# First-layer norm parameters by memset, tables behind x, a split final scaling, and unread products in two TensorE waits

## The diff under test

The first layer's norm rows and columns are written by memset instead of being loaded; only the other two columns of `ln_col` are still loaded, behind a semaphore of their own. ScalarE runs one activation with no use for its output ahead of the loop. GpSimd issues the loads of the tables and the router's weights after x has landed. In each layer TensorE runs four products that nobody reads after the router's first half and four after the fold. In the final scaling VectorE multiplies tile 0, GpSimd adds to it in two halves, VectorE does tile 1 in two halves, and each half is stored on its own.

```diff
--- before.py
+++ after.py
@@ -18,6 +18,7 @@
 TOPK = min(256, SEQ // 4)
 N_EXPERTS, N_GROUPS, D_FF = 16, 4, 512
 PER_GROUP = N_EXPERTS // N_GROUPS
+HALF = D_MODEL // 2
 LN_EPS, RMS_EPS, GN_EPS = 1e-5, 1e-6, 1e-6
 ALPHA = (2 * DEPTH) ** 0.25
 SCALE = HEAD_DIM ** -0.5
@@ -327,7 +328,11 @@
         hot_ready = sem("hot_ready")
         layer_in = sem("layer_in")
         lnp_in = sem("lnp_in")
-        lnp_first = sem("lnp_first")
+        cols_first = sem("cols_first")
+        first_set = sem("first_set")
+        tail_scaled = sem("tail_scaled")
+        tail_dve = sem("tail_dve")
+        tail_pool = sem("tail_pool")
         unit_in = [sem(f"unit_in{i}") for i in range(PLACES)]
         slots_free = sem("slots_free")
         xt_filled = sem("xt_filled")
@@ -561,24 +566,28 @@
                                                  src.rearrange("a p n -> (a p) n")).then_inc(over_w, 16)
                                 wait_apart(sp, over_w, (m + 1) * OVER_W)
                                 wait_apart(sp, over_pe, (m + 1) * OVER_PE)
-            for t in range(TILES):
-                sp.wait_ge(scaled, DEPTH * 2 * TILES + t + 1)
-                sp.dma_start(out[0, t * P:(t + 1) * P, :], xs[:, t, :]).then_inc(out_done, 16)
-            sp.wait_ge(out_done, 16 * TILES)
+            for h in range(2):
+                for t, semaphore in ((1, tail_dve), (0, tail_pool)):
+                    sp.wait_ge(semaphore, h + 1)
+                    sp.dma_start(out[0, t * P:(t + 1) * P, h * HALF:(h + 1) * HALF],
+                                 xs[:, t, h * HALF:(h + 1) * HALF]).then_inc(out_done, 16)
+            sp.wait_ge(out_done, 16 * 2 * TILES)
+            sp.wait_ge(cols_first, 16)
             sp.wait_ge(cols_in, 16 * (DEPTH + 1))
 
 
         @block.gpsimd
         def _(pool):
             links = [0]
+            for t in range(TILES):
+                pool.wait_ge(x_in[t], 16)
             pool.dma_start(tab[:, P:T_COLS], tables[:, P:T_COLS]).then_inc(consts_in, 16)
             pool.dma_start(wr[:, 0:KT * N_EXPERTS].rearrange("p (k e) -> p k e", k=KT),
                            w_router.rearrange("(k p) e -> p k e", p=P)).then_inc(consts_in, 16)
-            pool.dma_start(ln_g, in_g[0:1].broadcast_to([P, D_MODEL])).then_inc(lnp_first, 16)
-            pool.dma_start(ln_b, in_b[0:1].broadcast_to([P, D_MODEL])).then_inc(lnp_first, 16)
-            pool.memset(minus_half[:, :], -0.5).then_inc(pool_first, 1)
+            pool.memset(minus_half[:, :], -0.5)
+            pool.memset(ln_g, 1.0)
+            pool.memset(ln_b, 0.0).then_inc(pool_first, 1)
             pool.wait_ge(pool_first, 1)
-            pool.wait_ge(lnp_first, 32)
             pool.sem_inc(lnp_in, 32)
             pool.wait_ge(consts_in, 32)
 
@@ -637,11 +646,19 @@
 
             assert links[0] == POOL_LINKS, links
 
+            pool.wait_ge(tail_scaled, 1)
+            for h in range(2):
+                v = xs[:, 0, h * HALF:(h + 1) * HALF]
+                pool.tensor_tensor(v, v, ln_b[:, h * HALF:(h + 1) * HALF], ALU.add).then_inc(tail_pool, 1)
+
 
         @block.scalar
         def _(act):
             act.dma_start(ident, tables[:, T_ID:T_ID + P]).then_inc(ident_in, 16)
-            act.dma_start(ln_col[:, :, :], ln_cols[0]).then_inc(cols_in, 16)
+            act.dma_start(ln_col[:, 2:4, :], ln_cols[0, :, 2:4, :]).then_inc(cols_first, 16)
+            act.wait_ge(cols_in, 16)
+            act.activation(psums[:, 0, 0:1], ln_col[:, 0, 0:1], ACT.Identity, scale=ln_col[:, 0, 0:1],
+                           bias=ln_col[:, 1, 0:1])
             links = [0]
             with act.Fori(0, DEPTH) as l:
                 def link(ins):
@@ -658,6 +675,8 @@
                 def copy_xT(i):
 
                     act.wait_ge(cols_in, l * 16 + 16)
+                    if i:
+                        act.wait_ge(cols_first, 16)
                     for f in [f for f in range(XT_FILLS) if XT_BY[i][f] == "act"]:
                         act.wait_ge(xt_filled, l * (2 * XT_FILLS) + (i * XT_FILLS + f + 1))
                         for to, out_of, gain, bias in xT_parts(i, f):
@@ -1038,9 +1057,16 @@
                             transpose_x(1, 0)
                     if t == 0:
                         last.then_inc(mix_filled, 1)
+                def idle_run(count):
+
+
+                    for _ in range(count):
+                        mm(pp[2][:, :], ident, xs[:, 0, 0:NW], start=True, stop=True)
+
                 pe.wait_ge(mix_added, l * WO_CHUNKS + WO_CHUNKS - 1)
                 pe.wait_ge(wr_clear, 1)
                 route(0)
+                idle_run(4)
                 transpose_x(1, 1)
                 route(1)
                 pe.wait_ge(route_copied, l + 1)
@@ -1241,6 +1268,10 @@
             links = [0]
             dve.sem_inc(normed, 2 * TILES)
 
+            dve.memset(ln_col[:, 0, :], 1.0)
+            dve.memset(ln_col[:, 1, :], 0.0).then_inc(first_set, 1)
+            dve.wait_ge(first_set, 1)
+            dve.sem_inc(cols_in, 16)
             dve.memset(overs[:, :], 0.0)
             dve.memset(wr[:, KT * N_EXPERTS:(KT + 1) * N_EXPERTS], 0.0).then_inc(wr_clear, 1)
             with dve.Fori(0, DEPTH) as l:
@@ -1286,6 +1317,8 @@
                 def copy_xT(i, first, end):
 
                     dve.wait_ge(cols_in, l * 16 + 16)
+                    if i:
+                        dve.wait_ge(cols_first, 16)
                     for f in [f for f in range(first, end) if XT_BY[i][f] == "dve"]:
                         dve.wait_ge(xt_filled, l * (2 * XT_FILLS) + (i * XT_FILLS + f + 1))
                         for to, out_of, gain, bias in xT_parts(i, f):
@@ -1639,10 +1672,12 @@
 
             dve.wait_ge(lnp_in, DEPTH * 64 + 32)
             dve.wait_ge(normed, DEPTH * 4 * TILES + 2 * TILES)
-            for t in range(TILES):
-                dve.tensor_tensor(xs[:, t, :], xs[:, t, :], ln_g, ALU.mult).then_inc(dve_link, 1)
-                dve.wait_ge(dve_link, DEPTH * DVE_LINKS + t + 1)
-                dve.tensor_tensor(xs[:, t, :], xs[:, t, :], ln_b, ALU.add).then_inc(scaled, 1)
+            dve.tensor_tensor(xs[:, 0, :], xs[:, 0, :], ln_g, ALU.mult).then_inc(tail_scaled, 1)
+            for h in range(2):
+                v, at, end = xs[:, 1, h * HALF:(h + 1) * HALF], h * HALF, (h + 1) * HALF
+                dve.tensor_tensor(v, v, ln_g[:, at:end], ALU.mult).then_inc(dve_link, 1)
+                dve.wait_ge(dve_link, DEPTH * DVE_LINKS + h + 1)
+                dve.tensor_tensor(v, v, ln_b[:, at:end], ALU.add).then_inc(tail_dve, 1)
 
 
 def constants():
```

## The computation

```python
for l in range(DEPTH):                                   # DEPTH = 2
    proj = einsum('bsd,dn->bsn', x, w_in[l])             # D_IN = 5704 columns
    # three head groups read proj: stick-breaking, retention, sparse attention
    mix = einsum('bsm,md->bsd', concat([y_sb, y_ret, y_dsa]), w_o[l])
    x = layer_norm(ALPHA * x + mix, ln1_g[l], ln1_b[l])
    ffn = grouped_moe(x, w_router, w_gate[l], w_up[l], w_down[l])   # 16 experts, top 2 of one group
    x = layer_norm(ALPHA * x + ffn, ln2_g[l], ln2_b[l])
```

## Where the time went without the edit

| | |
|---|---|
| median of three runs | 2056.76 us |
| the profiled execution | 2056.75 us |
| span in its profile | 2054.4 us |
| TensorE busy (PE) | 1938.2 us, 94% |
| VectorE, ScalarE, GpSimd busy | 419.4, 279.1, 110.7 us |
| read from HBM | 551.55 MB, 269 GB/s over the span |
| mean granted TensorE clock | 0.982 of full |

### Profiler output for the unedited kernel

How to read it: one execution, slowest core, us unless ns; L and a number is a source line. 1 busy time by engine, 2 the same in 40 slices (tenths; PEclk the granted TensorE clock), 3 DMA queues, 4 the chain that set the end, 5 groups by cost and what they waited for, 6 DMA issues and landing times.

```text
span 2054.4 us, 21009 instructions
## 1 busy us (share of the span) xinstructions
PE 1938.2 (94%) x7744; PEld 923.8 (45%) x7745; DVE 419.4 (20%) x843; ACT 279.1 (14%) x549; POOL 110.7 (5%) x63
## 2 busy tenths in 40 slices
PE   7999999999899999999899999999998999999995
PEld 3545554544444443343354555544444434444331
DVE  0141100312411111212301411003124112112125
ACT  2111250100211110000111113301001101111000
POOL 3000003000210000000030000030003000000000
PEclk9999999999899999999999999999999999999998
DMA  9543333355499999999864333333646999999994
GB/s 343 181 135 117 126 114 126 121 186 194 186 421 421 421 421 421 421 420 421 326 226 144 129 119 122 123 123 123 238 154 244 422 420 421 421 421 421 421 421 174
DMA packets 78032, 555.16 MB, mean 270 GB/s; under 512 B 9536, under 2 KB 9920, under 8 KB 11488
## 3 DMA queue, kind: packets, MB, share of 16 engines
q1 hardware_dynamic: 74304, 538.08, 66.2%
q10 hardware_dynamic: 3136, 11.97, 1.5%
q0 software_dynamic: 480, 3.63, 0.4%
HBM read 551.55 MB, written 2.10 MB: 269 GB/s over the span
## 4 chain that ended last, share of the span: by engine, by line
issue 91%; POOL 5%; PE 2%; DMA 1%; DVE 1%; POOLq 0%; SPq 0%; DVEq 0%
POOL xs L595 2%; POOL xs L596 2%; PE pp L868 1%; DMA ring<-in_w_in 1%; POOL proj L618 0%; POOL yT L614 0%; PE pb L856 0%; POOL yT L615 0%; POOL yT L616 0%; DVE xs L1645 0%; DVE xs L1643 0%; DVE xs L1283 0%; POOL rstd L628 0%; SPq L493 0%; POOLq L589 0%
## 5 line engine op out<-in xcount | busy, mean ns | idle before, releaser
L868 PE MATMUL pp<-ring,xT 128*128 128x512 f32 (+1 forms) x1536 | 657.0, 584 | 7.6 <-DMA ring<-in_w_in 7.1
L868 PEld LDWEIGHTS pp<-ring,xT 128*128 128x128 f32 x1536 | 289.1, 191 | 329.0 <-issue 308.4
L1121 PE MATMUL pp<-ring,xT 128*64 128x512 f32 x1488 | 371.8, 593 | 3.3 <-DMA ring<-in_w_up 3.3
L1121 PEld LDWEIGHTS pp<-ring,xT 128*64 128x64 f32 x1488 | 119.7, 137 | 214.2 <-issue 212.4
L1166 PE MATMUL pb<-ring,ra 128*64 128x512 f32 x720 | 181.5, 601 | 21.9 <-DMA ring<-in_w_down 20.5
L881 PE MATMUL pp<-ring,yT 128*128 128x512 f32 x384 | 167.4, 597 | 9.3 <-ACT yT L733 6.7
L1568 DVE TENSOR_TENSOR yT<-yT,pp 128x512 f32<-128x512 f32 x128 | 87.6, 687 | 374.3 <-PE pp L1153 374.3
L1091 PEld LDWEIGHTS pb<-proj,xs 128*128 128x128 f32 x1024 | 119.6, 196 | 26.2 <-issue 24.3
L1121 PE MATMUL pp<-proj,xT 128*64 128x512 f32 x368 | 128.1, 594 | 0.0
L1091 PE MATMUL pb<-proj,xs 128*128 128x128 f32 x1024 | 125.7, 282 | 1.7 <-DVE proj L1516 1.7
L881 PEld LDWEIGHTS pp<-ring,yT 128*128 128x128 f32 x384 | 73.3, 192 | 100.9 <-issue 97.8
(11 more groups left out here) (225 smaller groups left out, 1171.3 us busy)
## 6 DMA issues: line engine op xcount, KB each, us to landing
ring<-in_w_up SPq DMA_DIRECT2D x96, 1024.0 KB, 13.3
ring<-in_w_gate SPq DMA_DIRECT2D x90, 1024.0 KB, 21.0
ring<-in_w_down SPq DMA_DIRECT2D x90, 1024.0 KB, 18.2
ring<-in_w_in SPq DMA_DIRECT2D x88, 1024.0 KB, 4.8
ring<-in_w_o SPq DMA_DIRECT2D x32, 1024.0 KB, 4.8
proj<-in_w_gate SPq DMA_DIRECT2D x26, 1024.0 KB, 20.9
proj<-in_w_down SPq DMA_DIRECT2D x26, 1024.0 KB, 16.7
proj<-in_w_up SPq DMA_DIRECT2D x20, 1024.0 KB, 13.5
```

What stands on the lines that cost most here:

```text
L868: last = mm(pp[2 * (c % 2) + t][:, 0:w], xT[:, k, t * P:(t + 1) * P], w_slice(u, kk, w), start=(k == 0), stop=(k == KT - 1))
L1121: last = mm(bank[rows, :], x[:, k, rows], w_slice(u + side, kk), start=(k == 0), stop=(k == KT - 1))
```

## A guess before measuring

The prediction took transfers to bound the start, TensorE the middle and VectorE the end, with TensorE idle in two routing waits. Its sum was 2056.8 - 5.0 (start) - 2.0 (end) - 1.6 (routing) = 2048.2 us, range 2044.5 to 2051.8.

## On the chip

New time over old: 0.9976, so close to no change.

The changed kernel takes 2051.16 us (median of 12 runs, 2048.48 to 2056.57); the kernel before, in as many runs beside it, 2056.55 us. The ratio is 0.9976, with a 95% interval of 0.9965 to 0.9987: by it 4.9 us less, between 2.7 and 7.2.

What follows compares the result with a forecast made beforehand.

Steps and rivals of the forecast that it cites:

- The start was called transfer-bound: At the start, DMA engines full at 424 GB/s; 2.1 MB fewer bytes ahead of the fourth weight unit save 5.0 us.
- the fourth weight unit as what counts: First TensorE pass needs four weight units, so bytes ahead of the fourth set the gain: 2.1 MB fewer, 5.0 us.
- that of the first unit: At the start, the first weight unit itself was to come 5 to 7 us sooner.
- The gain would be carried to the end: After the start TensorE is the bound with the ring full, so the 5.0 us gain was expected to last.
- Four products of 0.43 us fit in each routing wait: In routing waits of 3.35 and 4.13 us, products hold the clock for transposes and first gathering products: 0.8 us a layer.
- gap of 2 us: In each routing wait 2 us stay idle after the products, so 0.8 us a layer was counted, not up to 2.
- The final scaling on two engines was to save 2 us: At the end, bounded by VectorE, sharing with GpSimd ends both near 2048.0 instead of 2050.1 us: about 2 us gained.
- each engine's time from rows in which it ran alone: In the final scaling, VectorE halves were taken as about 1.15 us and GpSimd halves as 2.27 us, from its 4.52 us row.

## Afterwards

### Why the prediction was right in its range and wrong in its sum

The forecast was 2048.2 us, with 2044.5 to 2051.8 as its range; the measured 2051.16 us lies in the range, 3 us above the forecast. The main cause of the outcome is that two large gains, 6.6 us at the start and 6.6 us in the two routing stages, were partly given back by a longer restart of TensorE between the layers (5.5 us), a slower final scaling (2.2 us) and more time at half clock in the two attention stages (1.7 and 0.5 us). That the result lies so near is in good part luck: the sum was short of 1.6 us of gain at the start and 5.0 in the routing, and against that it lacked the 5.5 us lost between the layers and the 2.2 us in the attention stages, and had the end 4.2 us too good.

- **The start was called transfer-bound, worth 5.0 us by 2.1 MB at 424 GB/s.** The direction was right and the earlier start was kept; the term was too small. With the start changed alone the kernel took 2048.03 us, 8.8 us less than before (6.2 to 11.5), and the transposes of x's second tile came 6.1 us earlier. The step that was off is the one that took the fourth weight unit as what counts. TensorE's first pass, over four units, lasts 15.53 us in the trace before, without any wait in it, and 15.57 us in the changed kernel's; its gain of 6.55 us is that of the first unit, which came 6.6 us earlier (the prediction had 5 to 7 for it, but did not add it up). The clock, 0.63 of full from 18 to 22 us before and 1.00 in the changed kernel, made the pass no shorter, as TensorE now waited 1.2 us in it for weights. In the one traced execution layer 1's attention was 3.3 us shorter as well, with 5.8 us at half clock against 12.1; that fits the rest of the 8.8 us, but one trace does not show it for the median.
- **The gain would be carried to the end.** Right for the expert stages, which keep their length (476.13 and 476.03 us before, 475.90 and 476.12 after) although their DMA engines are full. In the attention stage of layer 0, 1.7 us were lost: in every kernel with the new start the clock fell for 3.4 us behind a TensorE wait of 2.4 us for GpSimd, which the kernel before also has, at full clock. The stretch in the changed kernel is 344.20 to 347.60 us:

```profile
core 0: us, PE busy (x) PEld busy (x) DVE busy (x) ACT busy (x) POOL busy (x), PEclk, DMA share, GB/s
344.20:347.60 3.40, 3.40 (x7) 1.64 (x6) 0.76 (x2) 0.00 (x0) 0.00 (x0) 0.51 0.45 188
```

- **Four products of 0.43 us fit in each routing wait, for 0.8 us a layer.** Mis-sized twice. A float32 product of 512 columns is two instructions and 0.92 us, so four take 3.70 us and leave no gap of 2 us. In the changed kernel each routing stage ran at full clock and became 3.3 us shorter, not 0.8. With the same products at 16 columns TensorE idled 2.35 and 3.00 us in the two waits, 13.6 us of the stage were at half clock again and it took 26.8 us. The clock does not hold each time, though: with the products alone 3.4 us of each stage were at half clock, and it was 2.5 us shorter.
- **What was not in the sum: the products' instructions.** This term stood at nothing, and it cost 5.5 us. At the end of the loop body TensorE jumps back to the layer's first instruction, and code is fetched for it while the loads of the next layer fill the DMA engines. Before, the last piece of it landed 2 us after the last product, hidden in the 6.8 us in which TensorE waited for VectorE's normalization. With the products in the program TensorE starts 12.2 to 12.5 us after its last product in all five kernels that had them and issued the loads as before, even with the products narrowed to 16 columns, where the kernel lost the whole 8.8 us of its new start (2056.87 us against 2057.83 before). In these five the last piece landed 8 to 9 us after the last product. With the weight loads held until the tile was normalized it landed after 3 us, TensorE started after 7.4 us, and the wait for VectorE showed again (one run, 2056.94 us, as the weights then came late). With the products alone the kernel took 2058.85 us, no less than before. The Trainium skill ("Runtime: NRT & Kernel Launch", section "Instruction fetch mechanics") says that code is fetched in blocks of 16 KiB by a DMA queue of the engine's own, and that a taken branch out of the blocks at hand stalls until its block is there. The traces agree: one more piece of about 0.016 MB went over the instruction queue in the gap (three with 0.05 MB against two with 0.03), and 70 instead of 68 over the execution.
- **The final scaling on two engines was to save 2 us.** Wrong in sign: VectorE's halves of 1.22 us became 3.25 and 3.35 us beside GpSimd's, GpSimd's became 3.25 and 3.32 instead of 2.26 us (half of a whole row's 4.52), and the stretch from the last statistics to the end grew from 18.70 to 20.92 us. The step that failed took each engine's time from rows in which it ran alone. With the same halves all on VectorE they took 1.22 or 1.23 us each and the stretch 18.36 us (one run, 2050.36 us). In the times the loss can't be seen: with the old scaling put back in the changed kernel it took 2052.85 us. The Trainium skill ("SBUF — State Buffer", section "Who interferes with whom") says that a VectorE instruction with two SBUF inputs contends with a GpSimd one that reads SBUF. The trace agrees: these additions and products have both inputs in SBUF, and the 9.0 us that the six halves took together, from 2037.58 to 2046.62 us, are about what they need one after the other (four of 1.22 and two of 2.26 are 9.4).

What stays open: which part of a run's spread (8 us between the fastest and the slowest of the changed kernel) comes from where half-clock stretches fall, and how much of the 2.4 us, which the products at 16 columns cost beyond boundary and routing, is the same. That another number of instructions would put the jump in a better place was not tried.

### What to carry to other kernels

Instructions that fill an idle wait are not free when the engine's program loops: look at the first instruction behind the jump in the profile, and where it says "issue" for longer than before, look at the instruction queue and at what loads are ahead of it. Size a filler by its own rows, as a float32 product counts twice. Before an elementwise tail is split over VectorE and GpSimd, look for a row in which both have all inputs in SBUF at the same time; here the split cost 1.8 to 2.2 us against the traces with whole tiles on VectorE, and halving on VectorE alone saved 0.3 to 0.8 us in its one trace.

### What the runs showed of the hardware that was not expected

- A restart of TensorE behind a backward jump took 12.3 us under full DMA load and at most 7.4 us with the weight queue silent, with the same instructions. Under the same load, without the unread products, it took at most 6.8 us.
- The granted clock fell for 3.4 us behind a wait of 2.4 us in one kernel and did not behind the same wait in another; the expert stages, at 421 GB/s with TensorE nearly always busy, took 475.8 to 476.1 us in layer 0 in six of the eight traces and 478.4 and 478.3 us in the two others, and 475.7 to 476.9 us in layer 1.
- A mean granted clock of 0.987 against 0.982, and even 0.983 for the kernel with the new start alone, says little of the time: the latter is 3.1 us faster by the medians than the changed kernel.
